# Loading the first modulation's weights by rows instead of by columns, with its pieces used together instead of one by one

### What is the reference?

```python
def modulation(cond, w, b):                       # w: (1024, 6*1024)
    mod = jax.nn.silu(cond) @ w + b
    return [m[:, None, :] for m in jnp.split(mod, 6, axis=-1)]

sh1, sc1, g1, sh2, sc2, g2 = modulation(cond, ada_w[i], ada_b[i])
u = rmsnorm(x, norm_gain[i, 0]) * (1 + sc1) + sh1
z = jnp.einsum('btd,de->bte', u, w_in)            # q, k, v, o and gates of the first mixer
...
x = x + g1 * rmsnorm(y, norm_gain[i, 1])
```

### What was edited?

The start's part is loaded and summed as the later parts are. `load_start(k)` issues one DMA for row unit k (128 rows, 8 KB each). `start_step(k)` makes four products of 512 columns, which add up in one bank over the eight units. `ada_row_out(P_START)`, `ada_turn(P_START)`, `modulate(P_START)` and `pre_factor(0, 0)` then give all shifts and scales at once, and one small DVE copy raises `start_mod` to 1; ACT and POOL wait for that 1 before every piece. All products of the pieces stand behind the turn. The q weights are issued behind the first five units instead of behind the first piece; the eight norms stand together on DVE, and `first_rstd` on PE stands behind step 2. `start_row_out`, `start_turn`, `start_modulate` and the memset of the sums are gone.

```diff
@@ SP
             def load_start(c):
                 n = START_AT[c]
-                for b in range(2):
-                    sp.dma_start(start_mem[n][:, b * D_MODEL:(b + 1) * D_MODEL].rearrange("p (k m) -> p k m", m=P),
-                                 ada_w[0, :, (b * KT + c) * P:(b * KT + c + 1) * P].rearrange("(k p) m -> p k m", p=P)
-                                 ).then_inc(start_full[n], 16)
-
-            load_start(0)
+                sp.dma_start(start_mem[n][:, :], ada_unit(P_START, c)).then_inc(start_full[n], 16)
+
+            for c in range(5):
+                load_start(c)
             load(0, w_in[0][0, :, 0:256], KT, 256, 2)
-            for c in range(1, 5):
-                load_start(c)
             for c, before in ((5, 0), (6, 1), (7, 3)):
                 sp.wait_ge(start_made, before + 1)
                 load_start(c)
@@ POOL
-                        pool.wait_ge(start_mod, c + 1)
+                        pool.wait_ge(start_mod, 1)
@@ ACT
-                if part in P_EARLY:
+                if part == P_START:
+                    a.wait_ge(start_made, KT)
+                elif part in P_EARLY:
...
-            def start_row_out(c):
-
-                a.wait_ge(start_made, c + 1)
-                if c >= 4:
-                    a.wait_ge(start_turned, c - 3)
-                a.activation(ada_mem[:, c % 4, :], AT[:, c % 2, 0:2 * P], ACT.Copy).then_inc(
-                    start_row if c < KT - 1 else ada_row, 1)
-
             def start_high(c):
-                a.wait_ge(start_mod, c + 1)
+                a.wait_ge(start_mod, 1)
...
+            high_first(0)
+            ada_row_out(P_START)
             for c in range(KT):
-                start_row_out(c)
-                if c == 0:
-                    high_first(0)
                 start_high(c)
@@ DVE
-            v.memset(AT[:, 0:2, 0:2 * P], 0.0).then_inc(sums_zero, 1)
...
                     first_rstd()
-                    link(v.tensor_scalar(scale_bias, cols[:, COL_ADAB + KT:COL_ADAB + 2 * KT], 1.0, None, ALU.add))
-                    start_norm(0)
-                    start_norm(1)
                     for c in range(KT):
-                        start_modulate(c)
-                        if c + 2 < KT:
-                            start_norm(c + 2)
-                        if c == 0:
-                            low_unit(0)
+                        start_norm(c)
+                    low_unit(0)
+                    modulate(P_START)
+                    pre_factor(0, 0)
+                    v.tensor_copy(wait_here[:, :], eps[:, :]).then_inc(start_mod, 1)
+                    for c in range(KT):
                         start_low(c)
-                    v.wait_ge(mod_ready, 1)
                     low_unit(1)
@@ PE
-            def start_step(c):
-
-                n = START_AT[c]
-                pe.wait_ge(start_full[n], 32 * (1 + START_AT[:c].count(n)))
-                rows_at = start_mem[n][:, :].rearrange("p (b k m) -> p k b m", b=2, m=P)
-                for odd in range(2):
-                    for j in range(4):
-                        k = 2 * j + odd
-                        w = 32 if k == 0 else 2
-                        ins = pe.matmul(AT[32 * j:32 * j + w, c % 2, 0:2 * P], silu(k), rows_at[:, k, :, :],
-                                        start=(odd == 0), stop=(odd == 1))
-                ins.then_inc(start_made, 1)
...
+            def start_step(k):
+
+                n = START_AT[k]
+                pe.wait_ge(start_full[n], 16 * (1 + START_AT[:k].count(n)))
+                for j in range(4):
+                    ins = pe.matmul(ada_out(P_START, j, k), silu(k), start_mem[n][:, j * 512:(j + 1) * 512],
+                                    start=(k == 0), stop=(k == KT - 1))
+                ins.then_inc(start_made, 1)
...
             for c in range(KT):
                 start_step(c)
-                if c == 0:
+                if c == 2:
                     first_rstd()
-                if c >= 2:
-                    start_tiles(c - 2)
-                start_turn(c)
-            start_tiles(KT - 2)
-            start_tiles(KT - 1)
+            ada_turn(P_START)
+            for c in range(KT):
+                start_tiles(c)
```

More of the change, by code:

```diff
@@ L109, in hybrid_step @@
         row_mem = sb("row_mem", [P, 3, D_MODEL])
-        ident, mean_w, ones, add_rows = (common[:, 0:P], common[:, P:2 * P], common[:, 2 * P:3 * P],
-                                         common[:, 3 * P:3 * P + 2])
+        ident, ones = common[:, 0:P], common[:, 2 * P:3 * P]
         with ExitStack() as place:
@@ L208, in hybrid_step @@
         START_AT = (0, 1, 2, 3, 4, 0, 1, 3)
-        scale_bias = pre_a[:, 1, :, 0]
         ffn_mem = ExitStack()
@@ L269, in hybrid_step @@
         start_full, start_made = [sem(f"start_full{n}") for n in range(5)], sem("start_made")
-        start_row, start_turned, start_mod = sem("start_row"), sem("start_turned"), sem("start_mod")
-        sums_zero = sem("sums_zero")
+        start_mod = sem("start_mod")
         early_full, early_made = [sem("early_full0"), sem("early_full1")], [sem("early_made0"), sem("early_made1")]
@@ L871, in ada_row_out @@
                     a.wait_ge(early_made[1], (TURN_N + KT) // 2)
-                a.wait_ge(ada_done, part)
+                if part != P_START:
+                    a.wait_ge(ada_done, part)
                 a.activation(ada_rows, ADA_BANKS[part][0], ACT.Copy).then_inc(ada_row, 1)
-            def start_row_out(c):
-                a.wait_ge(start_made, c + 1)
-                if c >= 4:
-                    a.wait_ge(start_turned, c - 3)
-                a.activation(ada_mem[:, c % 4, :], AT[:, c % 2, 0:2 * P], ACT.Copy).then_inc(
-                    start_row if c < KT - 1 else ada_row, 1)
             def start_high(c):
-                a.wait_ge(start_mod, c + 1)
+                a.wait_ge(start_mod, 1)
                 a.wait_ge(scaled_ready, c + 1)
@@ L1387, in start_norm @@
                 v.tensor_tensor(x_norm[:, k, :], xT[:, k, :], rstd, ALU.mult).then_inc(scaled_ready, 1)
-            def start_modulate(c):
-                if c < KT - 1:
-                    v.wait_ge(start_turned, c + 1)
-                else:
-                    v.wait_ge(ada_done, 1)
-                out = AT[:, c % 2, 2 * P + 4 * c:2 * P + 4 * c + 4]
-                ins = v.tensor_scalar(mod[:, 0, c, :], out[:, 0:2], cols[:, COL_ADAB + c:COL_ADAB + c + 1], None, ALU.add)
-                if c == KT - 1:
-                    ins.then_inc(mod_ready, 1)
-                v.tensor_scalar(pre_a[:, 0, c, :], out[:, 2:4], scale_bias[:, c:c + 1], cols[:, COL_GAIN + c:COL_GAIN + c + 1],
-                                ALU.add, ALU.mult).then_inc(start_mod, 1)
             def start_low(c):
@@ L1895, in silu @@
                 return silu_c[:, 0:32] if k == 0 else silu_c[:, 30 + 2 * k:32 + 2 * k]
-            def start_step(c):
-                n = START_AT[c]
-                pe.wait_ge(start_full[n], 32 * (1 + START_AT[:c].count(n)))
-                rows_at = start_mem[n][:, :].rearrange("p (b k m) -> p k b m", b=2, m=P)
-                for odd in range(2):
-                    for j in range(4):
-                        k = 2 * j + odd
-                        w = 32 if k == 0 else 2
-                        ins = pe.matmul(AT[32 * j:32 * j + w, c % 2, 0:2 * P], silu(k), rows_at[:, k, :, :],
-                                        start=(odd == 0), stop=(odd == 1))
-                ins.then_inc(start_made, 1)
-            def start_turn(c):
-                if c < KT - 1:
-                    pe.wait_ge(start_row, c + 1)
-                else:
-                    pe.wait_ge(ada_row, 1)
-                for b in range(2):
-                    at = 2 * P + 4 * c + 2 * b
-                    ins = pe.matmul(AT[:, c % 2, at:at + 2], ada_mem[:, c % 4, b * P:(b + 1) * P], add_rows, start=True, stop=True)
-                ins.then_inc(start_turned if c < KT - 1 else ada_done, 1)
             def ada_out(part, j, k):
                 return ADA_BANKS[part][0][32 * j:32 * j + (32 if k == 0 else 2), :]
+            def start_step(k):
[5 more added lines that the diff above has]
+                ins.then_inc(start_made, 1)
             def early_step(n, part, k):
@@ L1948, in ada_turn @@
                 pe.wait_ge(ada_row, part + 1)
-                pe.wait_ge(mod_ready, part)
+                if part != P_START:
+                    pe.wait_ge(mod_ready, part)
                 for t in range(4):
@@ L2048, in _ @@
             start_slots = []
-            pe.wait_ge(sums_zero, 1)
             def start_tiles(c):
```

### What does the profiler show before the change?

The page is one execution under the profiler, slowest core; times in us unless marked ns, Lnnn a source line. Parts: engine busy times, 40 slices in busy tenths (PEclk is TensorE's granted clock), DMA queues, the critical chain, the costliest instruction groups (busy, mean ns, idle before and its releaser), DMA issues.

```text
span 1897.6 us, 27239 instructions
## 1 busy us (share of the span) xinstructions
PE 1860.9 (98%) x11143; PEld 1670.4 (88%) x11143; DVE 905.0 (48%) x1682; ACT 623.0 (33%) x884; POOL 122.1 (6%) x145
## 2 busy tenths in 40 slices
PE   6999999999999999999999999999999999999998
PEld 5778987699978999888999999997788998899987
DVE  4416445565633565345442343436246563365633
ACT  4333233553311333244322222223235332233312
POOL 4101110010000000021000000000000000000002
PEclk8999999999999999999999999999999999999999
DMA  9934632733354222223222321326521322322221
GB/s 273 341 138 81 76 117 78 257 88 89 111 191 98 67 66 88 67 81 121 84 78 73 106 66 50 117 89 236 187 66 45 88 66 68 89 80 75 66 89 56
DMA packets 191971, 204.09 MB, mean 108 GB/s; under 512 B 8155, under 2 KB 157395, under 8 KB 188307
## 3 DMA queue, kind: packets, MB, share of 16 engines
q1 hardware_dynamic: 179075, 179.55, 31.6%
q0 software_dynamic: 4736, 12.66, 2.8%
q10 hardware_dynamic: 8080, 10.74, 1.7%
HBM read 190.28 MB, written 8.45 MB: 105 GB/s over the span
## 4 chain that ended last, share of the span: by engine, by line
PE 88%; DVE 6%; issue 2%; ACT 2%; DMA 1%; POOL 1%; SPq 0%; DVEq 0%; POOLq 0%; ACTq 0%
PE PJ L1963 42%; PE AT L1973 12%; PE PJ L2142 9%; PE PJ L1973 8%; PE PJ L2113 2%; PE AT L2017 2%; PE AT L1942 2%; PE AT L2337 1%; PE PJ L2017 1%; PE AT L2353 1%; DVE h_both L1352 1%; DVE uT L1335 1%; PE AT L2292 1%; PE AT L2350 1%; PE AT L2178 1%
## 5 line engine op out<-in xcount | busy, mean ns | idle before, releaser
L1963 PE MATMUL PJ<-h_both,w_high 128*128 128x320 f32 x3584 | 674.6, 310 | 0.0
L1963 PEld LDWEIGHTS PJ<-h_both,w_high 128*128 128x128 f32 x3584 | 562.4, 188 | 3.0 <-issue 1.7
L1779 DVE SCALAR_TENSOR_TENSOR sq<-PJ,cols,sq 128x127 f32<-128x127 f32 (+4 forms) x504 | 188.9, 430 | 237.4 <-ACT sq L1182 216.3
L1963 PE MATMUL PJ<-h_both,w_low 128*128 128x320 f32 x1280 | 291.6, 309 | 0.0
L1368 DVE TENSOR_TENSOR w_low<-ring,w_high 128x2048 fp32r<-128x2048 f32 (+1 forms) x64 | 142.1, 2220 | 167.5 <-ACT w_high L837 167.5
L1963 PEld LDWEIGHTS PJ<-h_both,w_low 128*128 128x128 f32 x1280 | 214.1, 188 | 0.0
L837 ACT ACTIVATE w_high<-ring 128x2048 fp32r<-128x2048 f32 (+1 forms) x64 | 118.8, 1856 | 204.9 <-PE PJ L1973 140.1
L2142 PE MATMUL PJ<-w_high,h_both 128*128 128x256 f32 (+1 forms) x672 | 160.2, 329 | 0.0
L1382 DVE TENSOR_TENSOR ring_low<-ring,w_high 128x2048 fp32r<-128x2048 f32 x37 | 84.6, 2286 | 130.6 <-ACT w_high L855 129.6
L1182 ACT ACTIVATE sq<-PJ,cols 128x640 f32<-128x640 f32 x80 | 70.9, 886 | 184.0 <-PE PJ L1963 184.0
L2142 PEld LDWEIGHTS PJ<-w_high,h_both 128*128 128x128 f32 x672 | 114.4, 190 | 15.7 <-issue 4.3
(11 more groups left out here) (331 smaller groups left out, 2663.1 us busy)
## 6 DMA issues: line engine op xcount, KB each, us to landing
ring<-in_ffn_w_up SPq DMA_DIRECT2D x88, 512.0 KB, 5.1
ring<-in_ret_w_in SPq DMA_DIRECT2D x24, 1024.0 KB, 7.6
ring<-in_ffn_w_down SPq DMA_DIRECT2D x40, 512.0 KB, 4.7
hT<-in_ada_w SPq DMA_DIRECT2D x14, 1024.0 KB, 6.9
ring<-in_ml_w_in SPq DMA_DIRECT2D x12, 1024.0 KB, 12.7
xT<-in_ada_w SPq DMA_DIRECT2D x11, 1024.0 KB, 7.0
turn<-in_ada_w SPq DMA_DIRECT2D x8, 1024.0 KB, 6.1
ring<-in_ret_w_out SPq DMA_DIRECT2D x6, 1024.0 KB, 5.1
```

The source lines that it names most:

```text
L1779: ins = v.scalar_tensor_tensor(o, z, scalar, o, ALU.mult, ALU.add)
L1963: ins = pe.matmul(PJ[:, s, b, 0:HALF], w[:, at + k * step:at + k * step + P], x[:, k, b * HALF:(b + 1) * HALF], start=(k == 0 and n == 0), ...
```

### How fast was the old version?

| | |
|---|---|
| time, median of 3 runs | 1898.85 us (1898.83 to 1899.48) |
| profiled execution, its own time | 1899.4 us |
| its span, first to last instruction | 1897.6 us |
| mean granted TensorE clock | 0.995 of full |
| PE busy | 1860.9 us, 98% |
| DVE busy | 905.0 us, 48% |
| ACT busy | 623.0 us, 33% |
| bytes moved | 204.09 MB |

### Did it help?

About level: a run takes 0.35% more time than it did.

The changed kernel takes 1905.23 us (median of 8 executions, 1904.38 to 1906.88); the kernel before, executed beside it, takes 1898.82 us (8 executions, 1898.17 to 1899.48). The ratio is 1.0035, with a 95% interval of 1.0026 to 1.0044: 6.4 us or 0.34% slower. The forecast was 1904.7 us, within 1901.5 to 1907.8. The profiled execution took 1906.02 us, its span is 1904.2 us; the profiled one of before took 1899.4 us with a span of 1897.6 us. The two spans differ by 6.6 us.

The account below looks back on a forecast made before the run. PE, 98% busy, bounds the kernel; before 57 us, transfers, then PE. Last unit 39.9, first product 46.5, plus 14.5 products and 2.05 low clock, taken as 62.9: 5.9 us later, 1904.7 us, range 1901.5 to 1907.8.

Parts of the forecast that it names:

- Loading: Transfers at the start: 8.39 MB by rows at 412 instead of 290 GB/s, 8.5 us less, last unit at 39.9 us.
- From the unit to the first product: Last step, row copy, transposes, modulation, first uT and u_low: from 39.9 us to a first product at 46.5 us.
- The low clock at the first products: PE's first products after idling: 4.1 us at half speed, costing 2.05 us on top of 14.5 us for eight pieces.
- The pace of the feeders: POOL and DVE making uT and u_low exclude each other: 2.02 us a piece, eighth u_low at 60.6 us.
- What moves at no cost: Moved q weights, norms, POOL's queue, ACT and DVE waits and SP's later loads: no added time.
- Behind 63 us: Everything behind the gate products, which start near 63 us, shifts by the same amount; PE is too busy to absorb it.
- No wait can arise: SP's later loads come 8 us earlier and PE's use of them 6 us later, so PE never waits for them.
- a clock that stays up: Rival: PE keeps full clock, POOL and DVE overlap freely; products end at 59.7, 2.7 us late, 1901.6; chance 0.06.
- The starving of DVE: Rival: POOL holds the shared interface for all sixteen operations; products end at 71.4, 14.4 us late, 1913.3; chance 0.07.
- The unchanged rate: Rival: row loading is no faster, the last unit lands at 48.4, 14.4 us late, 1913.3; chance 0.03.
- Absorption: Rival: half or more of the delay is absorbed later in the kernel, about 1900.5 us; chance 0.06.
- The gain: Rival: at 480 GB/s and full clock, products end at 54.9, 2.1 us sooner than before, 1896.8; chance 0.03.

Follow-up runs that it names:

- q_sooner: The changed kernel with the q weights loaded behind the first unit instead of behind the fifth: 1905.78 us, ratio 1.0038 to the kernel before.
- kept_busy: The changed kernel with useless products filling idle PE between the last steps, the transposes and the first product: 1902.54 us, ratio 1.0020 to the kernel before.
- halves: Row loading in two halves (2 KB runs), first half's products between the second half's steps: 1904.52 us, ratio 1.0034 to the kernel before.
- halves_busy: halves with q weights first in the queue, second half's steps and turn before pieces 2 and 3, and PE fillers: 1903.11 us, ratio 1.0022 to the kernel before.

### Why was the prediction right?

The first product was forecast for 46.5 us and came at 46.34, the gate products for 62.9 and came at 62.94. By its steps:

- **Loading.** The last unit: 39.9 forecast, 39.6 measured. From the last of x to that unit it took 25.1 us, 0.6 more than the 24.5 of the sum, and x was there 0.9 us sooner. The rate (412 expected, 382 to 419 in the stretches) held, and the run with 512-byte runs shows its cause. That x came sooner, and so paid for the slower loading, was luck.
- **From the unit to the first product.** 6.6 us forecast, 6.7 measured, with the low clock in the step (1.89) and in the transposes (1.11 for the 0.9 of the sum).
- **The low clock at the first products.** The cost was put at 2.05 us, half of the 4.1 us of the earlier trace rows. It lasted 5.1 us and so cost 2.55. Against that, eight pieces at full clock take some 14.1 us rather than 14.5 (16.59 less 2.55 is 14.04). The sum of the two was 16.55, the chain has 16.59: two small misses of opposite sign. That the forecast meets this execution to 0.04 us is luck as well, since the low clock lasted from 2.8 to 5.1 us in four profiles.
- **The pace of the feeders, the mis-sized term.** I took 1.20 + 0.82 = 2.02 us for a piece, with POOL and DVE excluding each other in full, as POOL's wide operation does in the earlier trace rows. POOL's sixteen took 13.82 us, 1.73 a piece: u_low cost POOL 0.56 to 0.69 us each time and not 0.82. The eighth u_low began at 57.99 us and not near 59.8. PE, delayed by its clock, never waited after the first product, so the miss did not move the time, and no low clock was caught up by such waits, as the forecast had reasoned for taking 62.9 and not 63.0 us. When the clock was kept up, PE did wait a little. The Trainium skill (GPSIMD Engine Reference, Key points) says that the two engines contend; the runs add that the price was 0.55 us a piece here and not the whole of DVE's 0.82.
- **What moves at no cost.** Held: the q weights' place (q_sooner); the norms, done at 32.0 us; POOL's queue, whose next load stands at 57.91 us.
- **Behind 63 us.** "Everything shifts by the same amount" held only roughly. The shift is 5.96 us at the gate products, 5.2 from about 345 us, and 6.6 from about 1322 us. Two waits of PE for later modulation units account for it, here in the changed kernel (engine line waited for: us in total, times, longest):

```profile
PE AT L1897 <- DMA turn<-in_ada_w: 1.2, 1, 1.2
...
PE AT L1897 <- DMA hT<-in_ada_w: 0.6, 1, 0.6
```

In the kernel before the second was 1.3 us, and the first is not among PE's waits at all. So the second gives 0.7 us back near 345 us, and the first takes 1.3 near 1322 us: 5.96 - 0.72 + 1.34 = 6.58. "No wait can arise" from SP's later loads was thus wrong at one place, by 1.2 us. These waits differ from kernel to kernel among the runs (hT 0.4 to 1.6 us, turn none to 1.2) with no order in them that I can name.

Of the rivals, a clock that stays up was refuted for the change itself (0.50 in three stretches) and measured as a possibility (3.2 us, as its price was put). The starving of DVE did not occur: each u_low was done 0.8 to 1.1 us after it began, with POOL's next operation under way. The unchanged rate was refuted by the 382 to 419 GB/s, and what it would have cost was measured: 8.2 us on top. Absorption did not occur. The gain asked for 480 GB/s or more; the stretches of the loading show 382 to 419. The profile of before had the answer in one row: before, PE was busy for 20.40 of 21.20 us up to 57 us, so whoever loads faster gains nothing there until the products that fill that time find their place again.

### What carries over to other kernels?

A faster transfer is worth only what the path behind the last one allows: count the hand-overs between the last arrival and the first use, and whether the partial results were feeding work in between. Summing over rows makes every result wait for the last row, while column pieces release work one by one; here that and the order it forced cost 14.2 us and the longer runs gave 8.2 back. When an engine has stood idle, cost the block behind it at half clock at first, and in a woven order cost each step at the place it holds in its engine's program, not at the time its data lands.

### What did the runs show of the hardware that I had not expected?

- The length of the runs alone moved the rate from 419 to 290 GB/s (long runs against 512 bytes), with the same rows, queue and order.
- The changed kernel had the full clock and lost it. Its stretches of 1 us show it return while PE works without a gap (x marks instructions), stay through the first of the idle time, and fall:

```profile
27.00:28.00 1.00, 1.00 (x12) 0.11 (x8) 1.00 (x2) 0.00 (x0) 0.00 (x0) 0.74 1.08 359
28.00:29.00 1.00, 0.71 (x8) 0.00 (x0) 1.00 (x2) 0.00 (x0) 0.00 (x0) 1.00 1.09 349
29.00:30.00 1.00, 0.00 (x0) 0.00 (x0) 1.00 (x3) 0.00 (x0) 0.00 (x0) 1.00 1.16 390
...
31.00:32.00 1.00, 0.00 (x0) 0.00 (x0) 1.00 (x2) 1.00 (x1) 0.00 (x0) 0.50 1.13 459
```

  From there to 51.4 us it stayed low, through three short steps with gaps between them and 5.1 us of unbroken products. In kept_busy the clock rose at about the same time, 28.8 us against 27.5, and before the first filler (29.98 us). So the fillers did not bring the full clock, they kept it, with PE busy for 8.60 of 10.50 us. Work of no use made the kernel 2.7 us faster.
- An idle stretch of 2.8 us on PE (halves, 47.6 to 50.4 us) was followed by 3.4 us at half clock that began only 1 us after PE had resumed. In halves_busy the same came of 2.5 us: idle from 36.1 to 38.6, at half from 39.5 to 42.9. The price came behind the gap, not in it.
- A u_low of 0.82 us on DVE costs a POOL piece 0.56 to 0.69 us, whichever of its two operations is held (1.73 us instead of 1.20 on the mean), where one wide POOL operation beside a DVE operation of 2.29 us had been held until 1.16 us past its end.
